# Hybrid attention and convolution trunk on eight cores: score steps placed among the next pair's projections, queries summed in PSUM, z gated by one SiLU

**Profiler page.** The page is one execution under the profiler, slowest core; times in us unless marked ns, Lnnn a source line. Parts: engine busy times, 40 slices in busy tenths (PEclk is TensorE's granted clock), DMA queues, the critical chain, the costliest instruction groups (busy, mean ns, idle before and its releaser), DMA issues. The chain is left out here.

```text
span 703.8 us, 11775 instructions; the slowest of 8 cores (698.3 to 703.8 us)
## 1 busy us (share of the span) xinstructions
PE 623.3 (89%) x4404; PEld 585.8 (83%) x4404; DVE 477.3 (68%) x971; ACT 274.6 (39%) x683; POOL 264.6 (38%) x249
## 2 busy tenths in 40 slices
PE   3686799999999999999999999886999998866888
PEld 2475789989989989989989889886889898856888
DVE  3859739769679678678687687529553246899633
ACT  5544122332433424315325233251551324757541
POOL 3866415526436435535436355000000001867110
PEclk9999789999999999999999999999899999998999
DMA  7735101501502402403303303242467955743471
GB/s 212 243 95 181 60 1 61 180 1 61 180 1 70 170 0 92 149 1 121 120 1 120 120 24 103 85 150 91 136 195 210 320 187 164 216 148 121 149 240 31
DMA packets 24776, 84.61 MB, mean 120 GB/s; under 512 B 3056, under 2 KB 4752, under 8 KB 24592
## 3 DMA queue, kind: packets, MB, share of 16 engines
q1 hardware_dynamic: 24720, 83.86, 37.0%
HBM read 83.33 MB, written 0.52 MB: 119 GB/s over the span
## 5 line engine op out<-in xcount | busy, mean ns | idle before, releaser
L145 PE MATMUL all_bank_p<-layer_h_hi,all_w_hi 128*128 128x336 f32 (+2 forms) x480 | 166.4, 347 | 14.9 <-DVE layer_h_lo L1037 14.9
L146 PE MATMUL all_bank_p<-layer_h_lo,all_w_hi 128*128 128x336 f32 (+2 forms) x480 | 161.9, 337 | 0.0
L147 PE MATMUL all_bank_p<-layer_h_hi,all_w_lo 128*128 128x336 f32 (+2 forms) x480 | 161.5, 336 | 0.0
L193 POOL TENSOR_TENSOR all_w_lo<-all_w_raw,all_w_hi 128x1024 fp32r<-128x1024 f32 x39 | 97.1, 2491 | 150.1 <-ACT all_w_hi L187 150.1
L145 PEld LDWEIGHTS all_bank_p<-layer_h_hi,all_w_hi 128*128 128x128 f32 x480 | 92.4, 192 | 21.3 <-issue 13.9
L147 PEld LDWEIGHTS all_bank_p<-layer_h_hi,all_w_lo 128*128 128x128 f32 x480 | 92.2, 192 | 6.3
L146 PEld LDWEIGHTS all_bank_p<-layer_h_lo,all_w_hi 128*128 128x128 f32 x480 | 92.4, 192 | 5.4
L762 ACT ACTIVATE at_x_or_values_and_prob<-all_bank_t,at_rstd_of_keys 128x80 f32<-128x80 f32 (+1 forms) x128 | 31.0, 325 | 132.7 <-PE all_bank_t L532 132.7
L930 DVE TENSOR_TENSOR at_rope_parts_or_mixed<-all_bank_p,all_sin 64x160 f32<-64x160 f32 (+3 forms) x120 | 69.7, 581 | 1.6
L927 DVE TENSOR_TENSOR at_rope_parts_or_mixed<-all_bank_p,all_cos 128x160 f32<-128x160 f32 (+3 forms) x60 | 35.1, 586 | 49.5 <-PE all_bank_p L147 36.6
L750 ACT ACTIVATE at_x_or_values_and_prob<-at_x_or_values_and_prob,at_bias 80x712 f32<-80x712 f32 x32 | 28.5, 891 | 81.6 <-DVE at_bias L990 81.6
(11 more groups left out here) (243 smaller groups left out, 1268.6 us busy)
## 6 DMA issues: line engine op xcount, KB each, us to landing
all_w_raw<-w SPq DMA_DIRECT2D x136, 512.0 KB, 5.0
at_x_or_values_and_prob<-xk SPq DMA_DIRECT2D x8, 512.0 KB, 7.2
all_w_raw<-xt SPq DMA_DIRECT2D x8, 512.0 KB, 4.0
ta_pp_weights<-pw SPq DMA_DIRECT2D x1, 1024.0 KB, 8.3
all_h_queries<-xq SPq DMA_DIRECT2D x1, 640.0 KB, 10.9
all_cos<-pw SPq DMA_DIRECT2D x1, 512.0 KB, 7.5
all_sin<-pw SPq DMA_DIRECT2D x1, 512.0 KB, 9.1
result<-ta_result SPq DMA_DIRECT2D x8, 64.0 KB, 1.5
```

Source lines behind the costliest of these rows:

```text
L145: pe.matmul(out, lhs[0], rhs[0], start=first, stop=False)
L146: pe.matmul(out, lhs[0], rhs[1], start=False, stop=False)
L147: return pe.matmul(out, lhs[1], rhs[0], start=False, stop=last)
L193: eng.tensor_tensor(self.lo[n % NW][:], self.raw[SPLIT[n] % NRAW][:], f(self.hi[n % NW][:]), ALU.subtract).then_inc(self.s_lo, 1)
```

**Old kernel.**

| | before |
|---|---|
| Time, median of 2 runs (us) | 706.66 (704.15 to 709.16) |
| The profiled execution: time, span of its slowest core (us) | 705.54, 703.8 |
| Busy share of that span: PE, DVE, ACT, POOL | 89%, 68%, 39%, 38% |
| PE busy in the five stretches 80-160, 160-240, 240-320, 320-400, 400-440 us | 76.21, 77.69, 77.42, 77.63, 39.08 us |
| DVE busy in the same stretches | 54.87, 62.67, 60.52, 60.52, 31.97 us |
| PE busy in the 20 us stretches from 440 to 540 us | 18.09, 15.32, 15.55, 18.66, 18.72 us |
| DVE busy in the same stretches | 12.70, 5.72, 16.91, 9.13, 11.71 us |
| Granted clock in the same stretches, share of full speed | 0.91, 0.92, 0.84, 0.99, 1.00 |
| From the start of DVE's turn of chunk 0 to that of chunk 1, in one pair | 410.63 to 416.46 us |
| 24 matmuls of 336 columns (one value chunk), first start to last start | 447.71 to 451.34 us |
| One score step and one transpose of values on PE, first to last start | 451.49 to 452.53 us |
| One exponential of a score step on ACT (L750) | 0.891 us |

**Task.**

```python
def _attention_branch(h, w_in, w_out, cos, sin):
    proj = h @ w_in                                   # q, k, v of 3 groups, and z
    qkv = proj[..., :3 * N_GROUPS * ATTN_WIDTH].reshape(B, S, 3, N_GROUPS, N_HEADS, HEAD_DIM)
    z = proj[..., 3 * N_GROUPS * ATTN_WIDTH:]
    q = _apply_rope(qkv[:, :, 0], cos, sin)
    k = _apply_rope(qkv[:, :, 1], cos, sin)
    v = qkv[:, :, 2]
    for g, (window, dilation) in enumerate(((128, 1), (512, 4), (2048, 16))):
        o_g, lse_g = _dilated_window_attention(q[:, :, g], k[:, :, g], v[:, :, g], dilation, window // dilation)
        ...
    wts = jax.nn.softmax(jnp.stack(lses, axis=0), axis=0)
    o = jnp.sum(wts[..., None] * jnp.stack(outs, axis=0), axis=0)
    return (o * jax.nn.silu(z)) @ w_out
```

**Change tried.**

- Score steps 2 and 3 of a pair move from the end of that pair to behind the projections of chunks 0 and 1 of the next (for the last pair: behind the first two projections of z). Steps 0 and 1 now stand behind chunks 9 and 10. On DVE each step's mask, maximum, read of values, inversion and normalisation follow one another in `after_scores`, where before the inversion and normalisation of a step came behind the mask and maximum of the next; the read of the fifth turned block of values now stands behind the rotation of the group-2 queries (chunk 2).
- The two transposes of probabilities that stood behind chunks 2 and 3 both stand behind chunk 3.
- The cosine part of a turned query chunk is put in the upper columns of the chunk's own PSUM bank, and the sum is made there; a bank of a query chunk is free only when its queries are done.
- z: norm on DVE, then one SiLU on ACT (before: an exponential on ACT and three operations on DVE), with four buffers for the normed z.
- The value products of a block are cut in four parts and put between the mixing steps of the next block.

```diff
@@ -252,6 +252,7 @@
     VCOPY = (1, 2, 2, 3, 3)
+    ZRING = 4
     own_sizes = [min(P, NOWN - i * P) for i in range(OWN_TILES)]
@@ -281,8 +282,8 @@
         turned = [rope[:, (2 + i) * HALF:(3 + i) * HALF] for i in range(2)]
-        q_straight, q_turned = rope[:, 4 * HALF:4 * HALF + NQ], rope[:, 4 * HALF + NQ:4 * HALF + 2 * NQ]
-        z_norm = [m.sb(f"z_normed{i}", [P, NQ]) for i in range(2)]
+        q_turned = rope[:, 4 * HALF:4 * HALF + NQ]
+        z_norm = [m.sb(f"z_normed{i}", [P, NQ]) for i in range(ZRING)]
         zsil = m.sb("silu_z", [P, HPAIRS, NQ])
@@ -372,6 +372,14 @@
             return bank_p[(NCH * hp + c) % 3]
...
+        def query_part(hp, c):
...
+            return bank_of(hp, c)[:, NQ:2 * NQ]
...
+        def qstep(hp, c):
+            return QSTEPS * hp + {2: 0, 1: 2, 0: 3}[CHUNKS[c][1]]
@@ -462,6 +470,8 @@
                         pe.wait_ge(s_zn, c0 + 1)
+                    elif c0 < NKQ and c0 not in KEY_CHUNKS:
+                        pe.wait_ge(s_rotq, NG * h0 + NG - CHUNKS[c0][1])
                     elif c0 < NKQ:
@@ -603,33 +613,35 @@
-                def mix(k):
+                def mix(k, s):
...
-                    for s in range(RES):
...
-                def third_group(k):
+                def third_group(k, part):
...
-                    for hp in range(HPAIRS):
+                    each = HPAIRS // RES
+                    for hp in range(part * each, (part + 1) * each):
@@ -657,12 +669,15 @@
                         project(hp, 0)
+                        scores(hp - 1, 2)
+                        transpose_v(hp - 1, 2)
+                        project(hp, 1)
+                        scores(hp - 1, 3)
                         transpose_v(hp - 1, 3)
-                        project(hp, 1)
+                        project(hp, 2)
                         transpose_v(hp - 1, 4)
-                        project(hp, 2)
+                        project(hp, 3)
                         transpose(hp - 1, 0)
-                        project(hp, 3)
                         transpose(hp - 1, 1)
@@ -684,52 +699,53 @@
                     project(hp, CV)
-                    if hp == 0:
-                        project(hp, CV + 1)
+                    project(hp, CV + 1)
                     scores(hp, 0)
-                    if hp > 0:
-                        project(hp, CV + 1)
                     transpose_v(hp, 0)
+                    project(hp, CV + 2)
                     scores(hp, 1)
                     transpose_v(hp, 1)
-                    project(hp, CV + 2)
-                    scores(hp, 2)
-                    transpose_v(hp, 2)
-                    scores(hp, 3)
                     if hp == 0:
...
                 last = HPAIRS - 1
+                project_z(0)
+                scores(last, 2)
+                transpose_v(last, 2)
+                project_z(1)
+                scores(last, 3)
                 transpose_v(last, 3)
-                project_z(0)
+                project_z(2)
                 transpose_v(last, 4)
-                project_z(1)
+                project_z(3)
                 transpose(last, 0)
-                project_z(2)
                 transpose(last, 1)
-                project_z(3)
+                project_z(4)
                 times_v(last, 0)
+                project_z(5)
                 transpose(last, 2)
-                project_z(4)
+                project_z(6)
                 transpose(last, 3)
-                project_z(5)
+                project_z(7)
                 times_v(last, 1)
-                project_z(6)
-                project_z(7)
                 pe.wait_ge(s_pT, RES * HPAIRS)
-                for kind, k in MIX:
-                    if kind == "x":
-                        mix(k)
-                    else:
-                        third_group(k)
+                for k in range(KC + 1):
+                    for part in range(RES):
+                        if k < KC:
+                            mix(k, part)
...
+                        if k > 0 and part > 0:
+                            third_group(k - 1, part - 1)
+                    if k > 0:
+                        third_group(k - 1, RES - 1)
                 for k in range(HPAIRS):
...
             def _(act):
-                def z_exp(hp):
+                def z_silu(hp):
                     act.wait_ge(s_zn, hp + 1)
-                    act.activation(zsil[:, hp, :], z_norm[hp % 2][:], ACT.Exp, scale=-1.0).then_inc(s_ez, 1)
+                    act.activation(zsil[:, hp, :], z_norm[hp % ZRING][:], ACT.Silu).then_inc(s_ez, 1)
@@ -818,6 +834,9 @@
                         w.act_hi(act, n + 2)
+                    if before:
+                        exps(hp - 1, 2)
+                        exps(hp - 1, 3)
                     if hp == 1:
@@ -835,15 +854,13 @@
                         v_copy(hp, 0)
-                        exps(hp, 0)
                         v_copy(hp, 1)
                         w.act_hi(act, n + 6)
+                        exps(hp, 0)
+                        v_copy(hp, 2)
                         exps(hp, 1)
-                        v_copy(hp, 2)
-                        exps(hp, 2)
-                        exps(hp, 3)
                 for hp in range(HPAIRS):
-                    z_exp(hp)
+                    z_silu(hp)
                 for k in range(KC):
@@ -853,7 +870,8 @@
                     pool.wait_ge(s_turn, NKQ * hp + c + 1)
-                    wait(pool, s_sc, 4 * hp)
...
+                    wait(pool, s_sc, 4 * hp if j > 0 else max(0, 4 * hp - 2))
                     g, to = CHUNKS[c][1], slice(KPLACE[c], KPLACE[c] + SIZES[c])
@@ -920,8 +938,8 @@
                     else:
-                        cos_part, sin_part = q_straight, q_turned
-                        wait(dve, s_rotq, NG * hp + CHUNKS[2][1] - CHUNKS[c][1])
+                        cos_part, sin_part = query_part(hp, c), q_turned
+                        wait(dve, s_qhi, qstep(hp, c))
                     cos, sin = (by_age(t[:, SETS[CHUNKS[c][0]][0]:][:, 0:n], c) if CHUNKS[c][1] == 2 and c in KEY_CHUNKS else chosen(t[:], c)
@@ -935,7 +953,8 @@
                     g = CHUNKS[c][1]
-                    n = QSTEPS * hp + {2: 0, 1: 2, 0: 3}[g]
+                    n = qstep(hp, c)
+                    q_straight = query_part(hp, c)
                     dve.tensor_tensor(q_straight, q_straight, q_turned, ALU.add).then_inc(s_qhi, 1)
@@ -953,18 +972,8 @@
                     dve.wait_ge(w.s_mm, USED[W_ZA + hp])
-                    wait(dve, s_zc, 3 * (hp - 1))
-                    dve.tensor_tensor(like_queries(z_norm[hp % 2][:]), like_queries(z_bank(hp)[:, 0:NQ]), cols(rstd[:], *QUERIES), ALU.mult).then_inc(s_zn, 1)
...
-                def z_silu(hp):
-                    n = 3 * hp
-                    dve.wait_ge(s_ez, hp + 1)
-                    ez = zsil[:, hp, :]
-                    dve.tensor_scalar(ez, ez, 1.0, None, ALU.add).then_inc(s_zc, 1)
-                    dve.wait_ge(s_zc, n + 1)
-                    dve.reciprocal(ez, ez).then_inc(s_zc, 1)
-                    dve.wait_ge(s_zc, n + 2)
-                    dve.tensor_tensor(ez, z_norm[hp % 2][:], ez, ALU.mult).then_inc(s_zc, 1)
+                    wait(dve, s_ez, hp - ZRING + 1)
+                    dve.tensor_tensor(like_queries(z_norm[hp % ZRING][:]), like_queries(z_bank(hp)[:, 0:NQ]), cols(rstd[:], *QUERIES), ALU.mult).then_inc(s_zn, 1)
@@ -997,6 +1006,13 @@
                     dve.tensor_scalar(prob[s][:], prob[s][:], den[s][:], None, ALU.mult).then_inc(s_norm, 1)
...
+                def after_scores(hp, s):
...
+                    mask_and_max(hp, s)
+                    v_read(hp, s)
+                    invert(hp, s)
+                    normalise(hp, s)
@@ -1077,15 +1093,15 @@
                     if hp > 0:
-                        invert(hp - 1, 3)
-                        v_read(hp - 1, 3)
-                        normalise(hp - 1, 3)
+                        after_scores(hp - 1, 2)
                     for c in range(1, 5):
...
                         if hp > 0 and c == 1:
-                            v_read(hp - 1, 4)
+                            after_scores(hp - 1, 3)
                         if c not in KEY_CHUNKS:
                             rotate_queries(hp, c)
+                        if hp > 0 and c == 2:
+                            v_read(hp - 1, 4)
                     if hp > 0:
@@ -1097,36 +1113,26 @@
                         near_copy(hp - 1, 1)
-                    mask_and_max(hp, 0)
-                    for s in range(1, 4):
-                        mask_and_max(hp, s)
-                        invert(hp, s - 1)
-                        normalise(hp, s - 1)
-                        v_read(hp, s - 1)
+                    for s in range(2):
+                        after_scores(hp, s)
                 last = HPAIRS - 1
-                invert(last, 3)
-                v_read(last, 3)
-                normalise(last, 3)
                 norm_z(0)
```

(63 more changed lines are left out.)

**Estimate beforehand.** PE was taken to set the pace, busy about 97% of the time through the eight pairs. A new wait of 28 us (seven times 4) against 17 won made 11 us slower: 717 us, range 699 to 732.

**After the run.** Run time went up by 6.7%.

The changed kernel is slower: 751.3 to 752.7 us against about 704 us, 1.067 times the time before (95% interval 1.063 to 1.071). The plain median of its 12 executions is 768.24 us; executions in which the cores of a die ran at a lower clock are in that median, and they are left out of every other time and ratio here. The tables by stretch are of core 0; the waits and timelines are of the slowest core of each profiled execution (core 7 in the changed kernel, whose seven pairs took 415.9 us) unless the text names a core.

What follows compares the result with a forecast made beforehand.

Steps and rivals of the forecast that it cites:

- Point 1: Before the second transpose of probabilities in each seam: PE waits for the fifth value read, a new 4 us a pair.
- Point 2: DVE in the seam: its series begins with turn 0 (3.3 us) once chunk 0 is projected; a step takes 4.2 us.
- Point 3: PE's new wait in each seam: 4 us a pair, counted seven times as 28 us lost.
- Point 4: PE's waits before score steps, 1.4 us a pair: spreading the steps wins back about 10 us over seven seams.
- Point 5: Behind the last pair, at z and the mixing: one SiLU and the finer mixing save 6 to 8 us.
- Point 6: Query rotation on DVE: about 2 us if its multiplications, fed from PSUM, cost 0.97 us and not 3.59.
- the quiet case: Query multiplications on DVE: 0.97 us, assumed for them when fed from PSUM, against 3.59 otherwise.

**Why the prediction was wrong.**

It forecast 717 us (699 to 732), 11 us slower; the kernel took 751 to 753, some 47 us slower. The direction was right, and so was the one wait it counted, in place and size. It failed in what it left out, a second delay on the list of ACT and the fall of the clock, and in a gain of the spread score steps that did not come: it had the seven pairs lose 18 us (28 for the wait, less 10 won), and they lost 52.

**The main cause of the measured time.** The score steps moved into the next pair's projections cost 56 us over seven pairs: they take 415.1 us on core 0, and with only the steps put back, 358.9 (on cores 3 and 7 the difference is 60 to 61 us, as the first pair is shorter there). Some 48 us of that are due to two instructions that the move left in the wrong place of an engine's list. On ACT the exponential of step 1 stood behind a value copy which waits for a transpose that now follows the next pair's first projection; on DVE the last value read stood behind the turn and rotation of a query chunk. With both moved the pairs took 366.7 us and the kernel 697.0 us, 0.987 times the time before; with either moved alone the pairs took 397 us. By the pair the parts add up: 50.9 us before, 7.1 of new waits (1.1, 1.6 and 4.4), 1.9 for the lower clock, less 1.6 of waits that are gone (0.9 for a mask, 0.7 for the queries), an estimate of 58.3, and a pair of the changed kernel took 58.0 to 58.8.

**Point 1: PE waits before the second transpose of probabilities, for the fifth value read. Right.** The trace has this wait, 4.4 us each time, and with the exponential's order mended 4.45 are still there, beside the 4 forecast. The forecast had the read end 18.8 us after chunk 0 of the next pair is projected (the terms it lists add up to 18.5); counted from the start of that chunk's turn it took 18.4 (214.6 to 233.0).

**Point 2: DVE starts the turn of chunk 0 as soon as it is projected. Wrong, and the term that was missed.** In the seam looked at, the passage from one pair to the next, it started 3.5 us late (chunk 0 ready at 211.1 us, turn at 214.6), having stood idle 6.1 us for the exponential. The prediction followed DVE against PE and took ACT's part of a step as a fixed 1.3 us; it did not follow ACT's own list, where the copy ahead waited. This made a wait of 1.6 us before the first transpose and one of 1.1 before score step 3; both are gone when the order is mended. So the new waits of a pair were 7.1 us, where the sum had 4. The exponential moved ahead of the copy gave back 18 us in the pairs (415.1 to 397.1). The Trainium skill, on the page "PSUM — Partial Sum Buffer", section "Engine vs sequencer instructions", says that ScalarE's queue is strictly first in, first out; by that rule, the trace agrees: the exponential whose bias was ready at 207.4 ran at 212.9, right behind the copy.

**Point 3: the wait costs its own length. Wrong.** During 6.7 us in which PE did next to nothing the granted clock fell to 0.50, 1.2 GHz, and it stayed there for about 4 us of work. With 16 extra matmuls in each seam, put into this wait, the clock stayed at 1.00 and the pairs took 13.5 us less, 1.9 a pair, although PE did more work. The single wait of 4.45 us, with the exponential mended, was followed by 0.50 too; with the value read moved as well, it was 1.7 us, the clock stayed near 1.00, and the pairs took 30.4 us less, 4.3 a pair for 2.7 of waiting. The Trainium skill, on the page "TensorE: Matmul & The Clock Gate", section "What's actually happening", gives these two levels, the lower for an idle engine; the trace agrees: stretches of 2 us show 0.50 and 1.00, and 0.60 and 0.69 only where it changed.

**Point 4: the spread score steps win back 10 us of waits. Wrong.** Those waits had two causes. Some 8.4 us in nine waits were for the mask of the step before (PE's waits in the kernel before, 60 to 620 us):

```profile
PE all_bank_s L145 <- DVE at_x_or_values_and_prob L986: 8.4, 9, 1.0
```

The changed kernel still has 9.1 us of them, now before step 3. The other waits, listed as "issue", were for the queries, and were removed by the sum in PSUM. With both late instructions mended and the steps spread, the pairs take 366.7 us, against 358.9 with the steps in their old places: in this kernel the spreading itself won nothing in the pairs. The 0.9 us wait for a mask is then gone, but one of 1.7 us before the first transpose stands in its place, and a middle pair takes 51.0 us against 50.0.

**Point 5: the SiLU and the finer mixing win 6 to 8 us. Right in sum, not in its reason.** The stretch from the last pair's first mask to the output falls from 94.4 to 86.8 us without the moved steps (84.7 with them); at most 1.0 of this comes with the sum in PSUM, which alone gave 93.4. What the SiLU and what the finer mixing won was not measured apart. But the wait for the normed z stayed, 4.1 us for 4.7, since it hangs on ACT's list too: in both kernels the first activation of z stands behind the last pair's probability copies. The SiLU also brings a table load of 1.28 us ahead of it on ACT, which the forecast did not count. DVE's timeline of the kernel before, and the waits and ACT's timeline of the changed kernel:

```profile
474.94 0.24 DVE L963 TENSOR_SCALAR at_silu_z<-at_silu_z 128x160 f32<-128x160 f32 x1 [11.89 <-ACT at_silu_z L732]
```

```profile
DVE at_z_normed L976 <- ACT at_silu_z L748: 13.5, 1, 13.5
```

```profile
522.73 1.28 ACT L748 ACT_TABLE_LOAD   x1
524.03 1.47 ACT L748 ACTIVATE at_silu_z<-at_z_normed 128x160 f32<-128x160 f32 x6
```

What went is the waits of the mixing: 6.5 us before (2.6, 1.5, 1.3 and 1.1), 1.5 after (0.8 and 0.7).

**Point 6: the queries in PSUM only shorten DVE's work. Too small.** The forecast took 2 us for the rotation and made no gain of it. Alone, this part brings the kernel from about 705 to 693.1 us, 0.983 times the time before. Of this 7 us are in the pairs: 0.9 in each of the five middle ones (50.9 to 50.0) and 2.2 in the first, where the clock fell in both kernels. Ahead of the pairs PE waits some 5 us less (3.4 for a block of split weights instead of 6.2, and none instead of 2.4 for the first queries). So the changed kernel carried a gain that its new waits hid; the change without this part was not tried.

**The last 7 us.** The second layer, whose code is the same, took longer in the changed kernel at a lower clock. Core 0 of the changed kernel, then of the kernel before, the same distance behind the output projection (start and end of each stretch, its length, busy time of PE, PEld, DVE, ACT and POOL, clock, DMA share, GB/s):

```profile
692.40:712.40 20.00, 18.05 (x137) 17.68 (x136) 9.90 (x27) 9.52 (x22) 1.18 (x3) 0.84 0.54 166
712.40:732.40 20.00, 18.39 (x128) 18.14 (x127) 5.79 (x16) 6.44 (x16) 1.82 (x4) 0.76 0.58 171
```

```profile
654.50:674.50 20.00, 18.19 (x161) 17.84 (x160) 8.90 (x27) 9.48 (x23) 0.00 (x0) 1.00 0.61 180
674.50:694.50 20.00, 18.12 (x148) 17.96 (x147) 7.44 (x23) 7.10 (x19) 1.83 (x4) 0.91 0.49 154
```

This is a matter of the core and the execution, not of the change alone. In the same execution of the changed kernel core 3 had a clock of 1.00 in both stretches and took 165.5 us from the first output matmul to the end, where six of the eight cores took 173.4 to 173.6; with the score steps in their old places two cores took 172.2 and 173.4 us, and core 0 took 164.0. Before, all eight took 164.2 to 166.7. Why the clock was lower on so many cores of the changed kernel stays open.

**What to carry to other kernels.**

When work of one stage is moved into the next, follow every engine's list through the seam and not only the two that exchange data: an instruction whose input is ready can stand behind one that the move has made late, here by 5.5 us. A wait on TensorE can cost more than its length: here a wait of 4.4 us was followed by some microseconds at half the clock, and one of 1.7 us in most seams was not. And a wait with no named releaser is still a wait for something: compare its end with the ends of the other engines' instructions.

**What the runs showed of the hardware that was not expected.**

- Filling TensorE's wait with useless matmuls made the kernel faster: 16 of 512 columns in each of seven seams took 13.5 us out of the pairs, as the granted clock then stayed at 2.4 GHz.
- A DVE multiplication of 160 float32 elements took 0.30 us from and to SBUF with POOL idle; those that write the high part of the split queries took up to 2.43 in the kernel before, 1.71 on average in the middle pairs; with its input in PSUM it took 0.37 to 0.39 us each time. So PSUM was the slower place alone and the faster one beside POOL. POOL in the kernel before, beside two slow multiplications (387.59 to 390.69 us, 3.10 us for the two) and beside the last such two (438.51 to 439.48 us, 0.97 us), which no split of a weight block follows:

```profile
387.45 0.80 POOL L865 TENSOR_TENSOR at_keys_lo<-at_rope_parts_or_mixed,at_keys_hi 128x288 fp32r<-128x288 f32 x1
388.21 2.38 POOL L193 TENSOR_TENSOR all_w_lo<-all_w_raw,all_w_hi 128x1024 fp32r<-128x1024 f32 x1
...
438.37 0.80 POOL L865 TENSOR_TENSOR at_keys_lo<-at_rope_parts_or_mixed,at_keys_hi 128x288 fp32r<-128x288 f32 x1
```

  So the 0.97 us that the forecast took for the quiet case was not quiet either. The Trainium skill, on the page "SBUF — State Buffer", section "Who interferes with whom", says that a `tensor_scalar` whose operands allow a 2-port mode can take the port pair that VectorE shares with GpSimd, and that whichever of the two engines issues first has the pair for its whole instruction while the other is fully blocked. By that rule the trace agrees: fourteen times in the kernel before the two from SBUF ran beside such a split of POOL, and each time they ended about 0.1 us after it (at 390.69 us for 390.59), while from PSUM they took 0.68 us. No run changed POOL's work alone, so that POOL held them rests on these times.
